# Taking the unread TensorE products out of the nine norm passages of a two-block transformer kernel

## The chip, the cores and the metric

The kernel runs on one core of a Trainium2 chip. The metric is the device time of one execution in microseconds (us). A matrix product runs on TensorE (PE in the rows, its weight loads PEld), elementwise work on VectorE (DVE), ScalarE (ACT) and GpSimd (POOL); SyncE (SP) issues the loads. The chip grants TensorE one of two clocks, 2.4 GHz (shown as 1.0) or 1.2 GHz (shown as 0.5).

## The reference

256 tokens of width 1024 pass through two blocks of two layers each. What matters here is only that every sub-layer ends in a norm:

```
h = swiglu(rmsnorm(x, pre0), w1, w3, w2);  x = x + 0.5 * rmsnorm(h, post0)
h = mixer(rmsnorm(x, pre1));               x = x + rmsnorm(h, post1)       # S5, then a gated convolution
h = swiglu(rmsnorm(x, pre2), ...);         x = x + 0.5 * rmsnorm(h, post2)
...                                        # second block, twice:
y = retention(h) or nsa(h);                x = layer_norm(ALPHA*x + g1*y); h = x*(1+sc2)+sh2
y = peer(h);                               x = layer_norm(ALPHA*x + g2*y)
```

Each sub-layer is a set of weight products in float32 accuracy, done as three products of high and low parts.

## The kernel before

The program is a chain of stages (function `stage`). A stage has one block of instructions for each engine, and the next stage begins on every engine only when all engines have ended their blocks. In the rows an engine that waits there is released by the sequencer's line 206 (PEq, DVEq). Weights come as 128x1024 tiles into a ring of four; ScalarE (line 142) and VectorE or GpSimd (line 147) split each into a high and a low part; TensorE multiplies (line 336 and, in the gated MLPs and PEER, lines 1179 and 1182).

A **passage** is the way from one sub-layer's last product to the next one's first. It has two halves. The method `leave` is the end of the old stage: ScalarE and VectorE take the row result from PSUM, work out the norm and update `x` (lines 473 to 560 of `Entry`, 785 to 830 of `ModEntry`). The method `enter_left` or `enter` is the beginning of the next stage: VectorE scales the second half of the rows (line 582 or 898), TensorE transposes `x` in 16 products of 128x128 (lines 591 and 594, or 964), ScalarE and VectorE make the high and low parts in `hT`, and `entering_products` (lines 1149 to 1154) multiplies the first two weight tiles as `hT` appears, column by column.

There are ten leaves. The tenth, `LastNorm`, writes the output and has no work for TensorE. In the other nine TensorE has nothing to do while the norm is worked out, and the kernel gives it 20 products of 128x128 by 128x512, line 444, written into PSUM bank 6, which nobody reads:

```
class Leaving:
    def warm(self, pe, n):
        for j in range(n):
            pe.matmul(k.ps[:, 6, :], k.gatedT[:, 0, 0, 0:P], k.gatedT[:, 0, :, :]...)
```

They wait for nothing. Six of the nine are `Entry` or `ModEntry` without a layer norm: in those, TensorE's block ends with them. In the three layer-norm passages, into the first PEER, into the shared keys and values and into the second PEER, eight transposes of the first half of `x` (line 833) stand behind them in the same block and wait for `l_normed`, ScalarE's line 791. Before PEER's transposes of the second half, VectorE must do line 898 in the next stage.

Of the kernel before, what the change touches and what calls it, by code (L numbers as in the profile page):

```python
# [63 lines left out]
PAIRS = ((0, 1, 16), (1, 2, 8), (3, 2, 4), (5, 3, 2), (8, 8, 1))  # L64
N_PAIRS = sum(na * nb for _, na, nb in PAIRS)
WARM, WARM_LN = 22, 24
LEAVE_WARM = 20
GATES = (2, 5, 10, 13)
N_RET, N_PEER0, N_KV, N_NSA, N_PEER1 = range(5)
NORMS = ((1, 0, None), (4, 3, 0), (7, 6, 1), (9, 8, 1), (12, 11, 2))  # L70
# [437 lines left out]
class Entry:  # L508
# [14 lines left out]
    def leave(self, s, block, last):  # L523
# [7 lines left out]
        @block.scalar  # L531
        def _(act):
            norm.squares(act, 0)
            norm.squares(act, 1)
            act.wait_ge(s["l_updated"], 1)
            act.activation(k.ps[:, 4:6, :].rearrange("p b n -> p (b n)"), k.x[:, 0, :], ACT.Square, scale=1.0 / 32,
                           accum_out=at(10)).then_inc(s["l_xsquared"], 1)
            act.wait_ge(s["l_xsquared"], 1)
            act.activation(at(14), at(10), ACT.Sqrt, bias=k.eps[:, 0:1]).then_inc(s["l_xrooted"], 1)
            for h in range(2):  # L540
                act.wait_ge(s["l_updated"], 2 + h)
                act.activation(k.ps[:, 4 + h, :], norm.half(k.x[:, 1, :], h), ACT.Square, scale=1.0 / 32,
                               accum_out=at(11 + h)).then_inc(s["l_xsquared"], 1)
            act.wait_ge(s["l_xsquared"], 3)
            act.wait_ge(s["l_xbias"], 1)
            act.activation(at(15), at(12), ACT.Sqrt, bias=at(13)).then_inc(s["l_xrooted"], 1)
# [16 lines left out]
        def _(pe):  # L563
            leaving.warm(pe, LEAVE_WARM)

# [193 lines left out]
class ModEntry:  # L759
# [9 lines left out]
    def leave(self, s, block, last, stored=None):  # L769
# [10 lines left out]
        @block.scalar  # L780
        def _(act):
            if not self.ln:
                norm.squares(act, 0)
                norm.squares(act, 1)
                return
            for tt in range(TT):
                act.wait_ge(s["l_moments"], tt + 1)
                act.activation(root(tt), aggr(tt)[:, 1:2], ACT.Sqrt, bias=k.eps[:, 2:3]).then_inc(s["l_rooted"], 1)
                if tt == 0:
                    act.wait_ge(s["l_inverse"], 1)  # L790
                    act.activation(k.x[:, 0, :], k.x[:, 0, :], ACT.Identity, scale=inv(0), bias=off(0)).then_inc(s["l_normed"], 1)
# [36 lines left out]
        def _(pe):  # L828
            leaving.warm(pe, LEAVE_WARM)
            if self.ln:  # L830
# [3116 lines left out]
```

## Time and profile before

| | |
|---|---|
| time, median of 3 runs | 3160.52 us (3157.17 to 3161.1) |
| the profiled execution | 3163.96 us, of which its span (first to last instruction) 3161.7 us |
| busy share of the span | PE 97%, DVE 73%, ACT 56%, POOL 41% |
| mean granted clock | 0.988 |

The nine passages, with the start of the 20 products, the start of TensorE's first instruction in the next stage, and the mean granted clock in the 14 us from the first (from 202, 347 and so on):

| passage into | products from | next stage from | clock |
|---|---|---|---|
| S5 | 202.01 | 207.74 | 1.00 |
| second MLP | 347.06 | 352.16 | 1.00 |
| third MLP | 537.12 | 543.15 | 1.00 |
| convolution | 728.10 | 733.82 | 1.00 |
| fourth MLP | 858.36 | 865.79 | 0.88 |
| retention | 1052.25 | 1057.36 | 1.00 |
| first PEER (layer norm) | 1263.02 | 1269.81 | 0.88 |
| keys and values (layer norm) | 2103.47 | 2110.76 | 0.83 |
| second PEER (layer norm) | 2309.32 | 2316.10 | 1.00 |

Times are us from the first instruction. In a row of a timeline the numbers are start and duration, then engine, line, operation, tiles, shapes and how many instructions are merged into it; in brackets how long the engine stood idle before, and who ended that. Durations of products are modelled ends; starts are measured. A row of windows gives the stretch and its length, the busy time of PE, PEld, DVE, ACT and POOL with their instructions, and then the granted clock, the DMA share and GB/s.

### The profile page before, as it was taken

The page shows a single profiled execution, that of the slowest core. Times are in us where ns is not written, and L with a number is a line of the kernel's source. Part 1 is how long each engine was busy: PE and PEld are TensorE (multiplying, and loading weights), DVE is VectorE, ACT ScalarE, POOL GpSimd, SP SyncE. Part 2 cuts the span into 40 slices and gives each one's busy share as a digit, 9 for nine tenths or more (in the row PEclk, how much of TensorE's full clock was granted, in tenths as well). Part 3 has the DMA queues.
Part 4 walks back from the last instruction along what each step waited for, and adds up shares of the span by engine and source line. Part 5 has one row for each costly group of instructions (what it writes and reads, how often), then busy time and mean ns, then how long its engine had stood idle before and what let it go on. Part 6 is the DMA issues. An engine that isn't in the chain of part 4 may idle for free. (4 is left out here: it accounts for less than half of the span.)

```text
span 3161.7 us, 59191 instructions
## 1 busy us (share of the span) xinstructions
PE 3077.2 (97%) x19032; PEld 2713.6 (86%) x19032; DVE 2312.1 (73%) x4662; ACT 1785.1 (56%) x3817; POOL 1295.7 (41%) x1336
## 2 busy tenths in 40 slices
PE   8999999999899999999999999998899999999998
PEld 8998888888788987999988888888589998888886
DVE  9977899998799563797755666665769795566666
ACT  6654655558755554557644555555655674455554
POOL 3233131325222005189865333312308996533332
PEclk9998999999999999999999999999999999999999
DMA  6541697994298564453355555554055436565554
GB/s 217 188 154 50 230 344 277 328 342 140 77 323 306 166 203 137 167 180 112 122 193 189 190 191 186 188 173 150 28 180 173 134 101 193 179 201 191 187 188 151
DMA packets 162154, 586.96 MB, mean 186 GB/s; under 512 B 18500, under 2 KB 19140, under 8 KB 161736
## 3 DMA queue, kind: packets, MB, share of 16 engines
q1 hardware_dynamic: 143408, 518.81, 48.7%
q10 hardware_dynamic: 18584, 66.13, 5.9%
q8 instruction: 84, 1.38, 0.2%
q14 instruction: 78, 0.64, 0.1%
HBM read 583.80 MB, written 1.06 MB: 185 GB/s over the span
## 5 line engine op out<-in xcount | busy, mean ns | idle before, releaser
L147 DVE TENSOR_TENSOR parts<-ring,parts 128x512 fp32r<-128x512 f32 x1650 | 1158.1, 730 | 344.1 <-ACT parts L142 322.5
L142 ACT ACTIVATE parts<-ring 128x512 fp32r<-128x512 f32 x1914 | 1139.8, 627 | 405.6 <-PE ps L336 313.6
L336 PE MATMUL ps<-parts,gatedT 128*128 128x512 f32 x4152 | 982.6, 390 | 5.0 <-issue 3.6
L336 PEld LDWEIGHTS ps<-parts,gatedT 128*128 128x128 f32 x4152 | 779.2, 188 | 162.7 <-issue 5.5
L1179 PE MATMUL ps<-hT,parts 128*128 128x512 f32 x2144 | 765.5, 396 | 0.6 <-DVE parts L147 0.6
L336 PE MATMUL ps<-hT,parts 128*128 128x256 f32 x5832 | 742.1, 286 | 3.7 <-PEq L206 1.9
L336 PEld LDWEIGHTS ps<-hT,parts 128*128 128x128 f32 x5832 | 715.7, 193 | 10.5 <-issue 6.5
L1775 POOL TENSOR_TENSOR gatedT<-acted,iota 128x256 fp32r<-128x256 f32 x224 | 208.1, 929 | 1110.1 <-PE ps L336 552.0
L1182 PE MATMUL ps<-hT,parts 128*128 128x256 f32 x2144 | 555.8, 280 | 0.0
L1179 PEld LDWEIGHTS ps<-hT,parts 128*128 128x128 f32 x2144 | 397.6, 188 | 82.7 <-DVE parts L147 1.2
L1182 PEld LDWEIGHTS ps<-hT,parts 128*128 128x128 f32 x2144 | 404.8, 189 | 21.5
L147 POOL TENSOR_TENSOR parts<-ring,parts 128x512 fp32r<-128x512 f32 x264 | 338.8, 1303 | 196.5 <-ACT parts L142 196.0
L1723 ACT ACTIVATE acted<-ps 128x256 f32<-128x256 f32 x208 | 80.0, 384 | 413.9 <-PE ps L1179 405.9
L1747 DVE TENSOR_TENSOR acted<-acted,ps 128x256 f32<-128x256 f32 x208 | 87.5, 421 | 270.4 <-ACT acted L1723 250.3
L1778 POOL TENSOR_TENSOR gatedT<-acted,gatedT 128x256 fp32r<-128x256 f32 x224 | 253.3, 1131 | 17.6
L336 PE MATMUL ps<-parts,hT 128*128 128x512 f32 (+1 forms) x984 | 221.1, 386 | 12.2 <-issue 4.2
L336 PEld LDWEIGHTS ps<-parts,hT 128*128 128x128 f32 (+1 forms) x984 | 181.1, 186 | 49.8 <-issue 8.4
L1368 DVE SCALAR_TENSOR_TENSOR big<-big,c_act 128x1024 f32<-128x1024 f32 x112 | 163.7, 1462 | 0.0
L1555 POOL TENSOR_TENSOR gatedT<-big,gatedT 128x256 fp32r<-128x256 f32 x114 | 137.8, 1209 | 9.0
L3132 PE MATMUL ps<-tmp 128*128 128x128 f32 x1024 | 135.4, 275 | 0.8 <-DVE tmp L3084 0.8
L3084 POOL TENSOR_SCALAR tmp<-iota,pickT 128x128 f32<-128x128 f32 x160 | 126.5, 805 | 2.3 <-DVE pickT L3022 2.2
L3132 PEld LDWEIGHTS ps<-tmp 128*128 128x128 f32 x1024 | 125.3, 191 | 1.2 <-DVE tmp L3084 1.2
(396 smaller groups left out, 2713.5 us busy)
## 6 DMA issues: line engine op xcount, KB each, us to landing
ring<-wts SPq DMA_DIRECT2D x957, 512.0 KB, 3.9
big<-mod_wts ACTq DMA_DIRECT2D x112, 512.0 KB, 6.7
big<-rows SPq DMA_DIRECT2D x15, 512.0 KB, 6.0
big<-mod_bias ACTq DMA_DIRECT2D x14, 512.0 KB, 5.6
big<-mod_rows SPq DMA_DIRECT2D x4, 512.0 KB, 4.8
big<-peer_keys SPq DMA_DIRECT2D x2, 1024.0 KB, 4.8
x<-x_in SPq DMA_DIRECT2D x1, 1024.0 KB, 5.1
big<-s_bc SPq DMA_DIRECT2D x4, 256.0 KB, 5.3
```

The lines of the kernel that those rows point to most:

```text
L142: act.activation(self.part(n, half, 0), self.raw(n, half), ACT.Copy).then_inc(self.hi_done, 1)
L147: v.tensor_tensor(self.part(n, half, 1), self.raw(n, half), self.part(n, half, 0).bitcast(F32), ALU.subtract).then_inc(self.lo_done, 1)
L336: last = pe.matmul(out, a(x), b(y), start=start and x + y == 0, stop=stop and x == 1)
L1179: both = lambda: pe.matmul(out, hi, k.hT[:, :, kc, :], start=kc == 0, stop=kc == KC - 1)
L1182: last = pe.matmul(out[:, 0:T], lo, k.hT[:, 0, kc, :], start=False, stop=False)
L1368: v.scalar_tensor_tensor(acc, self.tile(m), self.k.c_act[:, kc:kc + 1], acc, ALU.mult, ALU.add).then_inc(s["mod_used"], 1)
L1555: pool.tensor_tensor(k.gatedT[:, j % 2, 1, :], a, k.gatedT[:, j % 2, 0, :].bitcast(F32), ALU.subtract).then_inc(s["held"], 1)
L1747: last = v.tensor_tensor(sums(j, u), sums(j, u), bank(j, u)[:, 0:T], ALU.add)
L1775: pool.tensor_tensor(k.gatedT[:, j % 2, 0, :], k.acted[:, j % 2, :], bc(k.iota[:, 0:1], [P, T]), ALU.subtract).then_inc(s["gated_hi"], 1)
L1778: pool.tensor_tensor(k.gatedT[:, j % 2, 1, :], k.acted[:, j % 2, :], k.gatedT[:, j % 2, 0, :].bitcast(F32), ALU.subtract).then_inc(s["gate ...
L3084: last = eng.tensor_scalar(one2[:, g % 2, q, :], src, pick_at(1, t), pick_at(2, t), ALU.is_equal, ALU.mult)
L3132: last = pe.matmul(k.ps[:, g % 4, q * P:(q + 1) * P], one2[:, g % 2, q, :], one1[:, g % 2, q, :], start=True, stop=True)
```

## The change

The number of unread products in `leave` becomes zero. The loop in `warm` issues nothing, and nothing else is altered: no wait, no buffer, no order. The unread products at the stages entered without a `leave` (constants WARM and WARM_LN) keep their numbers.

```
-LEAVE_WARM = 20
+LEAVE_WARM = 0
```

The two callers, in `Entry.leave` and `ModEntry.leave`:

```
        @block.tensor
        def _(pe):
            leaving.warm(pe, LEAVE_WARM)
            if self.ln:                       # ModEntry only
                pe.wait_ge(s["l_normed"], 1)
                for kc in range(KC):
                    pe.transpose(self.turned(kc)[:, 0:P], k.x[:, 0, kc * P:(kc + 1) * P], k.ident[:, :])
```

## Rows read from the trace of the kernel before

**Rows 1.** The page: the engines' busy times, share of the span, instructions.

```profile
PE 3077.2 (97%) x19032; PEld 2713.6 (86%) x19032; DVE 2312.1 (73%) x4662; ACT 1785.1 (56%) x3817; POOL 1295.7 (41%) x1336
```

**Rows 2.** The instructions of line 444: duration in ns, first and last start.

```profile
L444 PE MATMUL ps<-gatedT x180: 388/389/393, 202.0 to 2313.6; 128*128 128x512 f32 x180
```

**Rows 3.** Timelines of PE and ACT, passages at 347 and 537.

```profile
347.06 4.70 PE L444 MATMUL ps<-gatedT 128*128 128x512 f32 x20
352.16 1.06 PE L591 MATMUL ps<-ident,tmp 128*128 128x128 f32 x8 [0.41 <-PEq L206]
...
351.47 0.29 ACT L546 ACTIVATE stat<-stat 128x1 f32<-128x1 f32 x1 [0.26 <-DVE stat L560]
...
537.12 4.69 PE L444 MATMUL ps<-gatedT 128*128 128x512 f32 x20
543.15 1.06 PE L591 MATMUL ps<-ident,tmp 128*128 128x128 f32 x8 [1.34 <-PEq L206]
```

**Rows 4.** Timelines of PE and DVE, passage at 1052.

```profile
1052.25 4.69 PE L444 MATMUL ps<-gatedT 128*128 128x512 f32 x20
1057.36 1.94 PE L964 MATMUL ps<-ident,x 128*128 128x128 f32 x16 [0.41 <-PEq L206]
...
1054.89 1.28 DVE L501 SCALAR_TENSOR_TENSOR x<-big,stat,x 128x1024 f32<-128x1024 f32 x1
```

**Rows 5.** Timelines of PE, ACT and DVE, layer-norm passage at 1263.

```profile
1267.56 1.03 PE L833 MATMUL ps<-ident,x 128*128 128x128 f32 x8
...
1265.48 1.25 ACT L791 ACTIVATE x<-x,stat 128x1024 f32<-128x1024 f32 x1 [1.12 <-DVE stat L824]
1268.18 0.29 ACT L788 ACTIVATE stat<-stat,eps 128x1 f32<-128x1 f32 x1 [1.45 <-DVE stat L816]
...
1269.01 0.17 DVE L896 RECIPROCAL stat<-stat 128x1 f32<-128x1 f32 x1 [0.86 <-PEq L206]
```

**Rows 6.** Timeline of PE: two idle times, in the convolution and at the 858 passage.

```profile
834.87 1.43 PE L336 MATMUL ps<-parts,hT 128*128 128x512 f32 x4 [3.88 <-issue]
...
865.79 1.47 PE L591 MATMUL ps<-ident,tmp 128*128 128x128 f32 x8 [2.74 <-PEq L206]
```

**Rows 7.** Windows: stretch, its length, busy times by engine, then granted clock, DMA share, GB/s.

```profile
835.00:840.00 5.00, 5.00 (x16) 3.92 (x17) 4.03 (x12) 4.93 (x13) 0.89 (x3) 0.66 0.00 0
865.00:870.00 5.00, 4.21 (x23) 4.24 (x24) 2.85 (x9) 2.78 (x8) 0.00 (x0) 0.66 0.58 205
...
1272.00:1277.00 5.00, 5.00 (x29) 5.00 (x30) 4.45 (x12) 3.95 (x11) 0.00 (x0) 0.66 0.77 311
...
2112.00:2120.00 8.00, 7.08 (x37) 7.11 (x38) 6.63 (x16) 6.25 (x16) 0.00 (x0) 0.57 0.27 110
...
537.00:551.00 14.00, 12.66 (x87) 11.43 (x86) 11.76 (x25) 9.43 (x25) 0.00 (x0) 1.00 0.45 164
...
2309.00:2323.00 14.00, 11.47 (x70) 9.60 (x69) 11.40 (x26) 7.00 (x17) 0.00 (x0) 1.00 0.40 150
```

**Rows 8.** Timeline of PE: landmarks behind the 543, 1263, 2103 and 2309 passages.

```profile
728.10 4.69 PE L444 MATMUL ps<-gatedT 128*128 128x512 f32 x20
...
1269.81 1.11 PE L964 MATMUL ps<-ident,x 128*128 128x128 f32 x8 [1.21 <-DVE x L898]
1279.29 40.48 PE L336 MATMUL ps<-hT,parts 128*128 128x256 f32 x336
...
2110.76 1.11 PE L964 MATMUL ps<-ident,x 128*128 128x128 f32 x8 [1.71 <-DVE x L898]
2121.42 2.80 PE L336 MATMUL ps<-hT,parts 128*128 128x256 f32 x22
...
2316.10 1.11 PE L964 MATMUL ps<-ident,x 128*128 128x128 f32 x8 [1.21 <-DVE x L898]
2325.11 40.48 PE L336 MATMUL ps<-hT,parts 128*128 128x256 f32 x336
```

**Rows 9.** Timeline of DVE in the last norm, where TensorE stands still.

```profile
3149.37 1.28 DVE L393 SCALAR_TENSOR_TENSOR tmp<-x,stat,big 128x1024 f32<-128x1024 f32 x1
```

## The prediction

> **What bounds the kernel now.** I read the page first: TensorE is busy in 97% of the span [rows 1], so what delays TensorE delays the end, and what frees another engine does not show. Then the instructions of line 444: 180 products of 0.389 us, nine bursts of 20 [rows 2]. They are counted in those 97%, but nobody reads them. A burst takes 4.7 us [rows 3]. So the question at each passage is who reaches the end of the stage last, TensorE with its burst or the engines that work out the norm, and I read the passages in the timelines engine by engine.
>
> At 347 TensorE's burst ends at 347.06 + 4.70 = 351.76 and ScalarE's last root (L546) at 351.47 + 0.29 = 351.76; TensorE goes on 0.40 us behind both [rows 3]. At 537 the burst ends at 541.81, and TensorE waits 1.34 us more for the others [rows 3]; at 858 it waits 2.74 us [rows 6]. The burst sets nothing at these. At 1052 it does: VectorE's last update ends at 1054.89 + 1.28 = 1056.17, the burst at 1056.94, and the next stage starts 0.42 us behind the burst [rows 4]. At 1263, a layer-norm passage, the eight transposes behind the burst end at 1268.59, ScalarE's root (L788) at 1268.47, and the stage starts at 1269.01 [rows 5]. So the norm's own chain is what the time of a passage is made of, and the bursts lie beside it, but for 0.8 us at 1052 and some tenths at the layer norms.
>
> Last I read the granted clock behind the passages and behind other waits of TensorE. After 3.88 us of waiting at 834.87 the clock of the next 5 us averages 0.66, which is 3.4 us at 1.2 GHz (5 x 0.34 x 2); after the 2.74 us at 865.79 again 0.66 [rows 6, 7]. After the waits of 1.34 us at 543.15 and 1.21 us at 2316.10 it stays at 1.00 [rows 3, 7, 8]. Two layer-norm passages with short waits between their transposes lost it all the same: 0.66 over 1272 to 1277, and 0.57 over 2112 to 2120, which is 6.9 us at 1.2 GHz [rows 7].
>
> **The change part by part.** It removes 180 products and their weight loads, adds and moves nothing, and puts no new wait in any queue. TensorE merely comes to waits that are already there, earlier.
>
> *Time freed.* At 1052 the stage would start 0.4 us after VectorE's end at 1056.17, so at 1056.6 instead of 1057.36: 0.8 us [rows 4]. At the layer norms the transposes of L833 could start when ScalarE's L791 ends, 1265.48 + 1.25 = 1266.73, not at 1267.56; but then ScalarE's root, over at 1268.47, ends the stage some 0.4 us later, at about 1268.87: 0.15 us for one such passage [rows 5]. If they run at 1.2 GHz their 1.03 us becomes about 2 and the gain is gone. I take 0, and 0.5 for the three as the bound. At the passages into the MLPs, S5 and the convolution it is nothing, for there the norm ends last. Nor do the norms get faster beside an idle TensorE: VectorE's 128x1024 operation takes 1.28 us beside the burst [rows 4] and 1.28 us in the last norm, where TensorE stands still [rows 9].
>
> *Time lost.* TensorE now stands still for 352.16 - 347.06 = 5.1 us, 543.15 - 537.12 = 6.0 us [rows 3], 7.4 us at 858 (the burst's 4.7 and the wait of 2.74) [rows 3, 6], and at 1263 until L791 is over, about 3.7 us (the burst starts 4.5 us ahead of 1267.56) [rows 5]. Each is longer than the 2.74 us after which the clock fell; so I let it fall at all nine. Three have lost it already [rows 7], so six falls are new: into S5, the second and third MLP, the convolution, retention and the second PEER.
>
> Price of a fall at an `Entry`: the stage from 543.15 to the next burst at 728.10, clock whole, takes 184.95 us; the same stage from 865.79 to 1052.25, with 3.4 us at 1.2 GHz in its first four, takes 186.46 [rows 3, 4, 6, 8]. That is 1.5 us, carried undiminished to the end of a 185 us stage. Nothing takes it up later.
>
> Price at a `ModEntry`: from the transposes to line 336 it takes 9.01 us at 2316.10 (no fall), 9.48 at 1269.81 (one stretch of 3.4 us), 10.66 at 2110.76 (two of them) [rows 7, 8]. That is 0.47 or 1.65; it is less, since TensorE waits there for ScalarE and VectorE to make `hT` anyway. I take the middle, 1.06, for retention and the second PEER. The first PEER may get the second stretch: half of 1.65 - 0.47, 0.6. Keys and values and the fourth MLP stay as they are.
>
> Sum: 4 x 1.5 + 2 x 1.06 + 0.6 - 0.8 = +7.9 us. Bounds of the prices: at an `Entry` 0.47 from below (the nearest row, were the other engines to hide it) and 1.5 + (1.65 - 0.47) = 2.7 from above, for two stretches; at a `ModEntry` 0.47 and 1.65.
>
> A rule of the Trainium skill stands against the return of the clock. In "TensorE: Matmul & The Clock Gate", Part 4 (PE-mode transpose), it says that transposes do not count for the clock gate as products do. By that rule a clock once lost stays at 1.2 GHz through the 16 transposes of every passage, and the time would be that of the first rival. Of the trace, 2309 to 2323 speaks against it, where the clock stayed at 1.00 though only transposes ran between burst and products; the 6.9 us at 2112 speak for it.
>
> **The rivals.** *Low for longer.* If the clock falls early in the stand-still and TensorE's transposes do not bring it back, the first products run at 1.2 GHz too, and each passage has two stretches, as the one at 2110.76 [rows 7, 8]. Then 4 x 2.7 + 2 x 1.65 + 1.2 (first PEER) + 1.2 (fourth MLP) - 0.8 = +15.7 us. Against it: at 865.79 and 1269.81 one stretch was enough.
>
> *Falls that cost little.* The fall may come and go while TensorE has nothing to do, and TensorE may be paced by `hT`, as at 1269.81: 6 x 0.47 - 0.8 = +2.0 us. For it: a part of a stretch can lie inside 5 to 7 us of standing still, where it costs nothing. Against it: an `Entry` paid 1.5 us.
>
> *The other side.* The clock does not fall anew, since short unconnected work is enough to hold it, and the change only frees the 0.8 us at 1052 and up to 0.5 at the layer norms: -0.8 to -1.3 us. It decides as soon as a new fall costs under 0.8 / 6 = 0.13 us on average. Against it: the waits of 2.74 and 3.88 us, both followed by a fall [rows 6, 7].
>
> That the products are not given up is no case: a loop over zero issues none.
>
> **How the numbers follow.** The profiled execution took 3163.96 us, 2.3 more than its span, and the median of the three runs is 3160.52, 3.4 lower; how many passages lost the clock in those I can't see. The sum moves the profiled execution to 3171.9 and the median to 3168.4 us (+0.25%); I predict the latter. A measurement of this kernel can tell about 0.2%, 6.3 us, from no change: the bound is 3166.8 and the forecast lies only 1.6 us above it.
>
> Chances: forecast 0.60, with its own range from 4 x 1.0 + 2 x 0.47 - 1.3 = +3.6 to 4 x 2.1 + 2 x 1.65 + 1.2 - 0.8 = +12.1 us (the prices at an `Entry` halfway to their bounds), so 3164 to 3172.6; low for longer 0.12 (3176.2); cheap falls 0.20 (3162.5); the other side 0.08 (3159.5). Of the forecast's case I put four fifths above the bound: 0.48, with the 0.12 of the first rival 0.60 slower. Faster by over 0.2% would need 6.3 us, and no row has more than 1.3 to give: 0.02. Same: 0.38. The range 3161 to 3174 takes in the forecast and the cheap falls and leaves out the other side and most of the first rival, just under 2 in 10.
>
> **What the profile after would show.** Right: no line 444; waits of 5 to 7.5 us before lines 591 and 964 and of about 4 before line 833; the clock at about 0.88 or less in the 14 us of each passage (1.00 at six of nine now); the mean granted clock down from 0.988 by about 0.003 (six stretches of 3.4 us at half, over 3161.7); stages of 186.5 us where 184.95 stood; the passage at 1052 shorter by 0.8 us up to its release; all other passages released at the same distance from their last real product. Wrong: a clock of 1.00 behind a stand-still of 5 us; a fall behind which the next landmark is in time; a norm that runs faster without the burst; or a VectorE or ScalarE operation of the passage that becomes longer, which none of these rows allows.

## The result, and the profile after

The changed kernel takes 3173.64 us (median of 5 runs, 3169.16 to 3174.28) where before took 3160.52 (5 runs): 13.1 us more, a ratio of 1.0041 with a 95% interval of 1.003 to 1.0051. That is slower, as forecast. The forecast was +7.9 us, 3168.4; the measured time lies above the forecast's own range (3164 to 3172.6), towards the first rival, and only 0.4 us inside the whole range of 3161 to 3174. The profiled execution took 3174.28 us, its mean granted clock 0.978 against 0.988.

The page of the changed kernel, span and busy times, beside [rows 1]:

```profile
span 3172.0 us, 58831 instructions
...
PE 3052.5 (96%) x18852; PEld 2695.3 (85%) x18852; DVE 2310.0 (73%) x4662; ACT 1784.4 (56%) x3817; POOL 1299.6 (41%) x1336
```

TensorE is busy 24.7 us less and the span is 10.3 us longer. The bursts that are gone took 42.3 us (9 x 4.7), so the rest of TensorE's work takes 17.6 us more. VectorE and ScalarE have the same work in the same time (2312.1 and 1785.1 before). So nothing in the norms became dearer; TensorE's own time moved.

Timelines of PE, ACT and DVE of the changed kernel, answering to [rows 3 to 6]:

```profile
352.92 1.94 PE L591 MATMUL ps<-ident,tmp 128*128 128x128 f32 x8 [4.91 <-PEq L206]
...
352.26 0.29 ACT L546 ACTIVATE stat<-stat 128x1 f32<-128x1 f32 x1 [0.26 <-DVE stat L560]
...
546.17 1.94 PE L591 MATMUL ps<-ident,tmp 128*128 128x128 f32 x8 [5.87 <-PEq L206]
...
869.64 1.94 PE L591 MATMUL ps<-ident,tmp 128*128 128x128 f32 x8 [7.27 <-PEq L206]
...
1058.94 1.28 DVE L501 SCALAR_TENSOR_TENSOR x<-big,stat,x 128x1024 f32<-128x1024 f32 x1
...
1060.61 3.14 PE L964 MATMUL ps<-ident,x 128*128 128x128 f32 x16 [4.14 <-PEq L206]
...
1271.39 1.09 PE L833 MATMUL ps<-ident,x 128*128 128x128 f32 x8 [3.60 <-ACT x L791]
```

The waits are near the ones expected: 4.9 to 7.3 us before line 591, 3.6 to 4.3 before line 833, and 4.1 before line 964 at retention, where 5 was the least expected. The releases at the passages of `Entry` are where they were: ScalarE's root ends at 352.55, the transposes start 0.37 us later. At 1060 the stage starts 0.39 us behind VectorE's end at 1060.22, so the 0.8 us are freed. But look at the eight transposes of line 591: 1.94 us where they took 1.06 in [rows 3]. TensorE's clock is at 1.2 GHz already when the next stage is released.

Windows of the changed kernel, the 14 us from the last real product of five of the passages (clock in the third field from the end):

```profile
201.00:215.00 14.00, 8.44 (x54) 8.01 (x53) 11.99 (x26) 9.79 (x25) 2.74 (x3) 0.76 0.20 75
347.00:361.00 14.00, 9.09 (x54) 8.62 (x53) 11.24 (x26) 9.90 (x25) 0.00 (x0) 0.76 0.40 136
...
861.00:875.00 14.00, 6.73 (x38) 6.18 (x37) 10.94 (x24) 8.24 (x25) 0.00 (x0) 0.76 0.24 87
...
1267.00:1281.00 14.00, 7.98 (x39) 6.91 (x38) 11.24 (x26) 6.38 (x15) 0.00 (x0) 0.71 0.40 151
2109.00:2123.00 14.00, 7.88 (x36) 6.65 (x35) 10.92 (x24) 6.02 (x14) 0.00 (x0) 0.63 0.21 75
```

0.76 is 6.7 us at 1.2 GHz (14 x 0.24 x 2), where the prediction counted one stretch of 3.4 us; 0.63 is 10.4 us. It is 0.76 at all six passages without a layer norm, and all nine lose the clock.

What counts is the part of it that lies behind the release. Windows of the changed kernel, 12 us from the release, at the second MLP and the convolution, and the timeline of PE there:

```profile
352.92:364.92 12.00, 12.00 (x76) 11.77 (x77) 7.52 (x17) 7.08 (x15) 0.00 (x0) 0.79 0.80 279
...
738.18:750.18 12.00, 12.00 (x80) 12.00 (x81) 8.64 (x22) 7.72 (x16) 0.30 (x4) 0.77 0.46 155
```

```profile
360.93 2.08 PE L1154 MATMUL ps<-hT,parts 128*128 128x256 f32 x16
...
738.18 1.94 PE L591 MATMUL ps<-ident,tmp 128*128 128x128 f32 x8 [5.56 <-PEq L206]
...
746.38 2.08 PE L1154 MATMUL ps<-hT,parts 128*128 128x256 f32 x16
```

Timeline of PE of the kernel before, the same landmark behind the releases at 352.16 and 733.82:

```profile
357.90 2.08 PE L1154 MATMUL ps<-hT,parts 128*128 128x256 f32 x16
...
739.63 2.08 PE L1154 MATMUL ps<-hT,parts 128*128 128x256 f32 x16
```

From the release to line 1154 it takes 360.93 - 352.92 = 8.01 us, against 357.90 - 352.16 = 5.74 before: 2.27 us lost, with 5.0 us at 1.2 GHz behind the release (12 x 0.21 x 2). The same for all nine, from the starts of line 1154, at the layer norms of the first line 336 behind it, and from the last real product to the release:

| passage into | at 1.2 GHz behind the release | lost behind it | release, against before |
|---|---|---|---|
| S5 | 4.1 | +1.25 | 0.0 |
| second MLP | 5.0 | +2.27 | 0.0 |
| third MLP | 2.9 | +1.34 | 0.0 |
| convolution | 5.5 | +2.39 | 0.0 |
| fourth MLP | 3.8 (3.4 before) | +0.20 | 0.0 |
| retention | 6.7 | +1.36 | -0.8 |
| first PEER | 8.9 (3.4 before) | +1.67 | -0.2 |
| keys and values | 5.5 (6.9 before) | -0.96 | +0.3 |
| second PEER | 7.9 | +1.74 | -0.2 |

The release into keys and values comes 0.3 us later because the eight transposes of line 833 ran at 1.2 GHz there (1.97 us instead of 1.03). The columns sum to +11.3 and -0.9, so +10.4 us, as much as the two spans differ by (10.3). That they agree so well is chance. The stages behind the passages into S5, the three MLPs, retention and the first PEER take the same time in both profiles, within 0.1 us, so the loss is carried through them. Elsewhere the profiles differ by -0.5 us (ahead of S5), -2.9 (in the convolution), +1.7 (between keys and values and the second PEER) and +1.6 (behind the second PEER), which cancel.

The first three differences also stand between two executions of the kernel before, profiled a second time below: -0.5, -3.1 and +1.6 us. The last does not. It is one more fall of the clock, 283 us behind the second PEER's release, where TensorE has waited 1.82 us in both kernels. Timelines of PE and windows, the kernel before first:

```profile
2597.79 42.43 PE L336 MATMUL ps<-parts,gatedT 128*128 128x512 f32 x186 [1.82 <-issue]
...
2599.00:2601.00 2.00, 2.00 (x10) 1.66 (x9) 2.00 (x4) 0.82 (x2) 0.99 (x2) 1.00 0.75 260
```

```profile
2606.51 33.83 PE L336 MATMUL ps<-parts,gatedT 128*128 128x512 f32 x141 [1.82 <-issue]
...
2608.00:2610.00 2.00, 2.00 (x6) 1.62 (x5) 2.00 (x3) 0.63 (x1) 0.56 (x1) 0.50 0.80 262
```

Of the ten profiles in this document, the four in which the second PEER's burst is gone or halved have this fall and lose 1.6 to 1.8 us behind that passage; the six with a burst that fills it lose 0.0 to 0.1. Why a burst should reach so far is not shown.

An `Entry` loses 0.43 to 0.46 us for each us at 1.2 GHz behind the release (0.31 into S5, where the transposes waited 0.42 us for VectorE before and that wait hides a part), a `ModEntry` 0.13 to 0.24 against a whole clock (9.0 us to line 336), because it waits for `hT`. The Trainium skill, "TensorE: Matmul & The Clock Gate", Terms, puts the penalty at half of the time at the lower clock: here `Entry` comes near it with 0.43 to 0.46 us for each, but for the 0.31 into S5, and `ModEntry` pays less than half of it.

### The profile page after: what moved, and what is told of

The parts are those of the page before. It is cut to its first block and busy times, and to the rows that moved or that the text cites. A ratio compares the mean times of both kernels' runs of the same rounds, so it can differ in the third digit from the quotient of the medians.

```text
span 3172.0 us, 58831 instructions
## 1 busy us (share of the span) xinstructions
PE 3052.5 (96%) x18852; PEld 2695.3 (85%) x18852; DVE 2310.0 (73%) x4662; ACT 1784.4 (56%) x3817; POOL 1299.6 (41%) x1336
## 3 DMA queue, kind: packets, MB, share of 16 engines
q8 instruction: 82, 1.34, 0.2%
HBM read 583.80 MB, written 1.06 MB: 184 GB/s over the span
## 5 line engine op out<-in xcount | busy, mean ns | idle before, releaser
L336 PEld LDWEIGHTS ps<-hT,parts 128*128 128x128 f32 x5832 | 714.8, 192 | 11.3 <-issue 6.8
L1778 POOL TENSOR_TENSOR gatedT<-acted,gatedT 128x256 fp32r<-128x256 f32 x224 | 254.5, 1136 | 17.6
L336 PE MATMUL ps<-parts,hT 128*128 128x512 f32 (+1 forms) x984 | 220.8, 386 | 12.2 <-issue 4.2
```

The source lines that it names most:

```text
L336: last = pe.matmul(out, a(x), b(y), start=start and x + y == 0, stop=stop and x == 1)
L1778: pool.tensor_tensor(k.gatedT[:, j % 2, 1, :], k.acted[:, j % 2, :], k.gatedT[:, j % 2, 0, :].bitcast(F32), ALU.subtract).then_inc(s["gate ...
```

## The experiments

All were run beside the kernel before on the same chip: the first four on one chip (before 3159.47 us, 28 runs), the last four on another (before 3159.68 us, 21 runs). None of them changes a value that is read.

**One kind of passage at a time.** In `Entry.leave`, and in a second kernel in `ModEntry.leave`:

```
-            leaving.warm(pe, LEAVE_WARM)
+            leaving.warm(pe, 0)
```

> The burst is given up only at the five passages that leave by the root-mean-square norm of Entry (S5, three MLPs, convolution); the four others keep their 20 products. Theory (the time goes into products that run at 1.2 GHz behind the release of the next stage): the five pay what they paid with all nine off, 1.25 + 2.25 + 1.35 + 2.4 + 0.2 = +7.4 us against the profiled execution of before, +9 where the fourth MLP kept its clock before. Clock about 0.76 in the 14 us of each of the five. Rival (the loss is made at the layer norms, where transposes stand between): under +3.

> The burst is given up only at the four passages of ModEntry (retention, first PEER, keys and values, second PEER). Theory: +0.55 + 1.5 - 0.65 + 1.55 = +3 us as with all nine off, up to +5 where the first PEER and the keys and values kept their clock before. This and the Entry run together give the whole +13. Rival (the passages are not independent, or the loss is made at the layer norms): the two do not add up, or this one has over +8.

Measured: `Entry` alone 3168.78 us (6 runs), +9.3, ratio 1.0032 (1.002 to 1.0044); `ModEntry` alone 3166.01 us (11 runs), +6.5, ratio 1.0019 (1.001 to 1.0028). The first is near what was expected (+7.4 to +9), the second above its +3 to +5. Together they make 15.8, with 13.1 for both at once, within the two intervals (each 3 to 4 us to either side). Windows of the first, at S5 (given up) and retention (kept):

```profile
201.00:215.00 14.00, 8.44 (x47) 8.01 (x46) 11.99 (x26) 9.78 (x25) 2.74 (x3) 0.76 0.21 75
1054.00:1068.00 14.00, 12.26 (x74) 10.31 (x73) 9.76 (x21) 7.15 (x20) 0.00 (x0) 1.00 0.42 150
```

Each passage answers to its own burst. The loss is not made at the layer norms: the five of `Entry` bring the larger part. In the profile of the first, the five lose 2.1, 2.3, 1.4, 2.4 and 0.2 us, 8.4 in all, near the 7.4 expected; in that of the second the four lose 3.0, as expected. The passages that keep their burst stay within 0.02 us of the first profile of before, but for keys and values in the first kernel, which held its clock there and took 1.7 us less. The second kernel's median moved by 6.5 and not by 3.0: its profile loses another 1.7 us in the fall behind the second PEER, for which the expectation had no term.

**Transposes instead of products.** The same time, another kind of work:

```
-LEAVE_WARM = 20
+LEAVE_WARM = 39
-            pe.matmul(k.ps[:, 6, :], k.gatedT[:, 0, 0, 0:P], ..., start=True, stop=True)
+            pe.transpose(k.ps[:, 6, 0:P], k.ident[:, :], k.ident[:, :])
```

> Each burst is 39 transposes of a 128x128 identity matrix into the unread bank instead of 20 products of 512 columns: as long in time (39 x 0.115 = 4.5 us), TensorE never idle. Theory one (it is standing still that costs the clock; any work holds it): as before, within 2 us, clock at 1.00 behind the bursts. Theory two (transposes do not count for the clock): as with no burst at all, +10 to +13 us, clock lost two stretches of 3.4 us at each passage.

Measured: 3162.67 us (11 runs), +3.2, ratio 1.0009 (1.0 to 1.0018). The interval reaches from no change to +5.7 us; theory one allowed 2, theory two asked for 10 to 13. Timeline of PE and windows of this kernel, the passage at 347 and the two that lose the clock:

```profile
346.94 4.42 PE L444 MATMUL ps<-ident 128*128 128x128 f32 x39
352.00 1.06 PE L590 MATMUL ps<-ident,tmp 128*128 128x128 f32 x8 [0.64 <-PEq L206]
```

```profile
346.00:360.00 14.00, 13.37 (x110) 12.77 (x109) 11.88 (x26) 9.95 (x26) 0.00 (x0) 1.00 0.47 181
...
855.00:869.00 14.00, 10.99 (x83) 10.66 (x82) 11.45 (x27) 9.24 (x25) 0.00 (x0) 0.88 0.35 122
...
2099.00:2113.00 14.00, 11.18 (x80) 10.30 (x79) 11.69 (x26) 6.28 (x15) 0.00 (x0) 0.88 0.20 75
```

The clock stays whole at seven passages of nine and falls at two of those where it falls behind products too. Transposes hold it. They also bring it back, as the third MLP of the changed kernel shows (windows and timeline of PE):

```profile
548.00:549.00 1.00, 1.00 (x7) 1.00 (x6) 0.13 (x1) 0.64 (x2) 0.00 (x0) 0.50 0.94 356
549.00:550.00 1.00, 1.00 (x10) 1.00 (x8) 0.78 (x3) 1.00 (x4) 0.00 (x0) 0.92 1.05 426
...
549.32 0.36 PE L1149 MATMUL ps<-hT,parts 128*128 128x256 f32 x1
```

0.92 leaves 0.16 us at 1.2 GHz, so the clock rose at 549.16, before the first product at 549.32; since its last product of the old stage TensorE had run only the 16 transposes from 546.17 on. What the Trainium skill says of transposes ("TensorE: Matmul & The Clock Gate", Part 4), on which the prediction's first rival leaned, is not borne out here, for transposes of float32. Why the median is still 3.2 us above before stays open: the mean clock of its runs (0.987 to 0.989) is that of before, and in its profile the nine passages take 2.4 us less than in the first profile of before.

**Half a burst, early or late.** Ten products where 20 stood, at all nine; and, in `Entry` alone, nine products that wait for the first half's root:

```
-LEAVE_WARM = 20
+LEAVE_WARM = 10
```

```
-            leaving.warm(pe, LEAVE_WARM)        # Entry.leave
+            pe.wait_ge(s["l_xrooted"], 1)
+            leaving.warm(pe, 9)
```

> 10 products instead of 20 at all nine: TensorE stands still 2.3 us less than with none, so 2.8 to 5.1 us at Entry. If the fall is a matter of how long TensorE has stood still before the release: the clock falls later, one stretch instead of two, half or less of the loss, +3 to +6 us. If a stand-still of over 2.7 us costs two stretches however long it is: +9 or more.

> At the five passages of Entry, 9 products instead of 20, and they start late: TensorE waits for the root of the first half's norm (l_xrooted) before them, some 2.6 us after its last real product, so that they end about at the release. ModEntry keeps its 20. If the length of the unbroken stand-still is what costs: 2.6 us instead of 5 to 7.5, the fall comes at some of the five and is over sooner, +0 to +4 us, well under the +9 of no burst at these five. If it is the amount of work in the passage: as with ten early products, half of the loss, +4 to +5. If work just ahead of the transposes brings nothing back: +9.

Measured: ten early 3166.01 us (11 runs), +6.5, ratio 1.0018 (1.0009 to 1.0027); nine late 3164.03 (11 runs), +4.4, ratio 1.0012 (1.0002 to 1.0021), against +9.3 with none at those five. Both lie a little above what was expected of a loss that goes with the length of the stand-still (+3 to +6, and up to +4). The +4.4 lies where the other reading, the amount of work, put it (+4 to +5), but its interval, +0.6 to +6.6, does not decide between the two. With ten early TensorE stands still 2.3 us less at each passage and half the loss is left; the profile shows the `Entry` passages at 1.00, 0.88 or 0.76, so none, 3.4 or 6.7 us at 1.2 GHz, and the times of its runs lie between 3158.93 and 3174.59, wider apart than any other kernel's here. With nine late, the timeline of PE and windows at two passages:

```profile
347.93 3.52 PE L444 MATMUL ps<-gatedT 128*128 128x512 f32 x9 [2.47 <-ACT stat L539]
351.87 1.21 PE L592 MATMUL ps<-ident,tmp 128*128 128x128 f32 x8 [0.41 <-PEq L206]
...
732.56 2.36 PE L444 MATMUL ps<-gatedT 128*128 128x512 f32 x9 [2.85 <-ACT stat L539]
735.33 1.06 PE L592 MATMUL ps<-ident,tmp 128*128 128x128 f32 x8 [0.41 <-PEq L206]
```

```profile
345.00:359.00 14.00, 11.12 (x71) 9.40 (x70) 10.60 (x25) 9.61 (x25) 0.00 (x0) 0.88 0.40 138
348.00:350.00 2.00, 2.00 (x7) 1.59 (x8) 1.58 (x5) 1.67 (x5) 0.00 (x0) 0.69 0.00 0
...
729.00:743.00 14.00, 10.74 (x77) 9.35 (x76) 12.20 (x32) 10.48 (x27) 0.30 (x4) 1.00 0.20 76
```

At 732 the clock held through 2.85 us and the passage cost nothing. At 347, behind a wait of 2.47 us, it fell 0.8 us into the burst (0.69 over two us is 1.2 us at 1.2 GHz, so from 348.8); the nine products took 3.52 us instead of 2.36 and ended after the norm, so the release came 1.5 us later, and then the transposes ran at nearly full speed (1.21 us). Into S5 and the third MLP the clock fell too, though the wait was 2.85 us as at 732, and the release came 1.1 and 1.6 us later; at the fourth MLP, behind 4.85 us, it came 2.2 us later. The late burst does bring the clock back (3.4 us at 1.2 GHz at 347, where it is 6.8 without a burst), but it pays for it in the place where the burst should be free: 1.1, 1.6 and 1.6 us at the first three passages against 2.1, 2.3 and 1.4 in the profile with none at the five. A burst helps when it keeps the clock, and little when it wins it back.

**Bursts fitted to the passages.** Each burst as long as its norm (the keys are the entry's number):

```
-LEAVE_WARM = 20
+LEAVE_WARM = {1: 22, 2: 20, 3: 24, 4: 22, 5: 30, 10 + N_RET: 16, 10 + N_PEER0: 16, 10 + N_KV: 19, 10 + N_PEER1: 16}
...
+            if ln and self.left:                 # ModEntry.enter, before its transposes
+                Leaving(k, s, 0).warm(pe, 3)
```

> The bursts are fitted to each passage: 22, 20, 24, 22 and 30 products at the five of Entry (no wait left but the 0.4 us of the release), 16 at retention (frees the 0.8 us), 16, 19 and 16 at the layer norms (so that the transposes behind them start when the rows are there), and three more products in the next stage of each layer-norm passage while VectorE does its line 898. Theory (clock alone): no fall at any of the nine; against the profiled execution of before the fourth MLP gains 1.5, the first PEER 0.5, keys and values 1.65, retention 0.8: -4 to -4.5 us there, and -1.5 to -3 us in the median, whose executions have lost the clock less often. Rival (the falls of before are of no account in the median, or a longer burst delays the release): within 1 us of before or slower.

Measured: 3157.15 us (11 runs), -2.5, ratio 0.9987 (0.9978 to 0.9996): faster than both kernels. Timeline of PE at the fourth MLP and windows of two passages that lost the clock before:

```profile
853.12 6.96 PE L444 MATMUL ps<-gatedT 128*128 128x512 f32 x30
860.56 1.06 PE L591 MATMUL ps<-ident,tmp 128*128 128x128 f32 x8 [0.48 <-PEq L206]
```

```profile
853.00:867.00 14.00, 13.52 (x86) 11.90 (x85) 11.95 (x27) 9.75 (x25) 0.00 (x0) 1.00 0.37 131
...
2093.00:2107.00 14.00, 11.88 (x69) 9.62 (x68) 11.69 (x26) 6.13 (x14) 0.00 (x0) 1.00 0.20 75
```

The clock is 1.00 at all nine. Against the first profile of before the passages take 4.5 us less: 1.5 at the fourth MLP, 1.7 at keys and values, 0.6 and 0.2 at the PEERs, 0.8 at retention, and 0.3 more at the third MLP, where the release comes 0.3 us later behind 24 products. The 0.8 and 0.2 at each PEER are earlier releases; the rest, 3.6 us, is the clock.

**The two kernels once more**, for what differs from one execution to the next:

> The kernel before once more, for the spread of its passages: the sum of the nine from the last product to a landmark 130 products behind the transposes should be lower than in the first profile by up to 3.6 us, where the clock holds at the fourth MLP, the first PEER or the keys and values.

> The changed kernel once more: clock lost at all nine again, for two stretches of 3.4 us or more; the sum of the nine passages within 2 us of the first profile of it, though where the stretches lie against the release differs from passage to passage.

Before took 3158.04 us (clock 0.989), its nine passages 1.5 us less than in its first profile, 1.2 of it at keys and values, with one stretch of 3.4 us instead of two. Outside the passages it differs too, by 4.5 us in all: from line 336 behind the convolution's entry to that stage's last product it takes 113.8 us with 3.4 at 1.2 GHz, where the first profile has 117.0 with 6.8. After took 3173.90, all nine passages without the clock again, though into S5 only for 3.4 us and not for the two stretches expected; they take 10.8 us more than in the first profile of before, 12.2 more than in the second. Windows at keys and values of before, and into S5 of after:

```profile
2097.00:2111.00 14.00, 11.24 (x63) 9.86 (x62) 11.54 (x27) 6.73 (x16) 0.00 (x0) 0.88 0.20 75
```

```profile
202.00:216.00 14.00, 8.43 (x60) 8.40 (x60) 12.06 (x25) 9.27 (x26) 2.74 (x3) 0.88 0.21 75
```

Five of its passages differ by 0.2 to 1.5 us from the first profile of it, up or down: where the stretches lie differs from one execution to the next, and the sum hardly changes.

## Why the prediction was right, and where it fell short

**Right.** The norm's chain ends the passage last and nobody gets faster; the 0.8 us at retention; the fall of the clock at all nine passages; that the loss is carried undiminished: no stage between two passages takes the time up, as those that are equal within 0.1 us in both profiles show. That the time came out inside the range is in part luck. Two steps of the sum were too low, and the range, made wide for the cheap falls and a part of the first rival, held the result by 0.4 us.

**The step that failed: "Price of a fall".** I took the price from the fourth MLP, whose clock fell 0.5 us behind the release at 865.79 and for one stretch, and so counted falls of one stretch. But the burst of that passage had kept the clock for 4.7 us. Windows of the kernel before:

```profile
865.00:866.00 1.00, 0.21 (x2) 0.24 (x3) 0.22 (x3) 0.30 (x1) 0.00 (x0) 1.00 0.00 0
866.00:867.00 1.00, 1.00 (x8) 1.00 (x7) 0.87 (x2) 0.00 (x0) 0.00 (x0) 0.65 0.00 0
```

Without the burst it falls 2.0 to 5.0 us behind the last real product, ahead of the transposes of line 591 or 964 at eight passages and 0.5 us behind the release at retention, and stays low for 6.8 us, or 10.2 at the layer norms (first profile), more than half of it behind the release at all but the third MLP. That is what the first rival described, but not for its reason (transposes hold the clock and bring it back) and not at its price: four `Entry` passages at 1.25 to 2.4 us, mean 1.8, where I said 1.5 and the rival 2.7; the two new `ModEntry` falls at 1.4 and 1.7 where I said 1.06, and 1.7 at the first PEER for 0.6 (0.2 in the second profile). Sum in the profiled executions: +10.4 for +7.9. The mean clock was forecast 0.003 lower and is 0.010 lower for the same reason.

**The second step: the sum against the profiled execution.** I moved the median by a sum made against an execution that stood 3.4 us above it; the changed kernel's stands 0.6 above its own. Those 2.8 us and the 10.3 of the profiled executions make up the 13.1. The first profile of before had three passages at a lower clock that I counted as paid, and more falls elsewhere than the second one. The prediction noted that the medians' falls can't be seen; it should have carried that, some 3 us, as a term of the range. Nor had it a term for a fall outside the passages, and the one behind the second PEER costs 1.6 to 1.8 us in the two profiles of the changed kernel; the difference of the first spans hides it, because the convolution took 2.9 us less there.

**The rivals.** "Falls that cost little" is out: none of the six new falls cost under 1.25 us behind the release in the first profile, none under 0.9 in the second. "The other side" is out: the clock fell at every one. That fitted bursts gain and none at all loses, each passage with its clock, and that transposes in their place keep most of it, shows that the bursts matter through the clock, but for the 1.2 us by which 20 products hold up the releases at retention and the two PEERs.

## What to carry to other kernels

Work that nobody reads can be worth its instructions when TensorE would stand still for several us between two stretches in which it sets the time: here 180 products, which hold up one release by 0.8 us, save 13 us. Give such a burst the length of the gap and no more: too short and the clock falls, too long or too late and it holds up the release. And price a fall of the clock by the time at 1.2 GHz behind the point where TensorE is wanted again, not by the fall itself, and against several executions, because where it falls is not the same in each.

## What was not expected of the hardware

Transposes held the granted clock at 1.00 as products do, at seven of nine passages, and brought it back. In the late kernel a wait of 2.85 us left the clock whole at one passage (732), the same wait lost it at two others, and one of 2.47 us lost it too (347); a wait of 1.82 us at one and the same place kept it in the kernel before and lost it in the changed one (2606): the length of a wait alone does not settle it. And the same program loses its clock at different places from one execution to the next. The time of before lay between 3156.71 and 3162.89 us on one chip; the clock of its runs goes with that (0.990 in one at 3157.74, 0.987 in one at 3161.80), but that nothing else moved it is not shown.
